# Down-projection of a split-precision decoder kernel: the low parts of the weight panels on GpSimd instead of VectorE

## The chip, the cores and the metric

The kernel runs on one core of one Trainium2 chip. The metric is the device time of one execution in microseconds (us), the median of three runs. The engines are called by their names here and by the profile's short names in its rows: TensorE is PE (its weight loads are PEld), VectorE is DVE, ScalarE is ACT, GpSimd is POOL, and SyncE, which issues most DMAs, is SP.

## The reference, cut to what matters

The program is a decoder trunk of two layers over 256 tokens and a model width of 2048. Per layer it runs a token sublayer (retention heads beside sliding-window attention), a layer norm, and then a channel sublayer, of which the last product is the down-projection:

```python
h = causal_depthwise_conv(x @ w_ffn_up[i], ffn_conv_w[i], ffn_conv_b[i])
gate, up = jnp.split(h, 2, axis=-1)
ffn = (jax.nn.silu(gate) * up) @ w_ffn_down[i]      # (256, 5632) @ (5632, 2048)
ple = (p[i] @ w_ple_proj[i]) * jax.nn.sigmoid(x @ w_ple_gate[i] + b_ple_gate[i])
x = layer_norm(DEEPNORM_ALPHA * x + ffn + ple, ln2_g[i], ln2_b[i])
```

All tensors are float32. Only the down-projection is touched by the change.

## The kernel before, in words

Each float32 operand of a large product is split into two parts that TensorE takes in its rounded float32 format: a high part, which is the rounded value, and a low part, which is the value minus the high part. A product is then the sum of three: high by high, low by high, high by low.

**Weights.** They are streamed from memory in panels of 128 by 2048 elements (1 MB each), through four slots. Panel number `at` uses slot `at % 4`. For each panel, SyncE issues the DMA into `raw` once TensorE has finished with the panel that had the slot before (`load`, semaphore `panels_used`); ScalarE writes the high part `w_hi` (L520, an activation copy, semaphore `hi_split`); VectorE writes the low part `w_lo` as `raw` minus `w_hi` (`split`, L858 and L859, semaphore `panels_split`). `w_lo` lies on the same bytes as `raw`, so the subtraction is in place.

**The down-projection.** `w_ffn_down` makes 44 panels per layer, here called panel 0 to panel 43 of the stage. Panel j is rows 128j to 128j+127 of the weight. Its activations are the 128 by 256 piece j of the gated product, which ScalarE rounds (L820, semaphore `g_hi`) and of which VectorE writes the low part (L1266, semaphore `g_split`), into one of four slots of `xT`. TensorE then does 24 matmuls of 512 columns for each panel: for each of 2 halves of the tokens and 4 banks of PSUM, `w_lo` by the high activations, `w_hi` by the high ones, and `w_hi` by the low ones (`down`, `wide`, `panel`; L1346). It waits for `g_split` and for `panels_split` at the start of a panel. All eight PSUM banks are accumulated over all 44 panels. The last two panels (42 and 43) are done together by `last_pair`, bank by bank: three matmuls of panel 42, then three of panel 43, and so on. Ahead of `last_pair` TensorE waits for all 44 values of `g_split`.

**The order on each engine** is written out by hand. On ScalarE and on VectorE `down_step(j, i)` does one panel of the stage: ScalarE the high part of the weights and of the activations; VectorE the low part of the weights and then of the activations. The first five of these steps lie among what is left of the up-projection's last group of chunks: on VectorE `convolve(half, p, i)`, with p from 0 to 3 (L1203, four of L1214, four of L1214, L1193 and L1225), on ScalarE `begin_conv` (L788, L799, L807). On VectorE, the order from panel 0 on is: step 0, `convolve(0, 3)`, `convolve(1, 0)`, step 1, step 2, `convolve(1, 1)`, step 3, `convolve(1, 2)`, step 4, `convolve(1, 3)`, step 5 and so on to 43. In `convolve`, VectorE waits for its own result (`link`) after every second L1214. After step 43 VectorE takes the residual sums and the statistics of the layer norm (L870, L871), bank by bank.

**GpSimd** has almost nothing to do. It issues the loads of small vectors, and it makes the low part of the first panel of three other stages (`split_entry`, L445), with its own semaphore `entry_split`. After the load of the second layer norm's vectors it has no work until the next layer's first panel. At the very end it scales and shifts one quarter of the output (L508, L510).

Of the kernel before, what the change touches and what calls it, by code (L numbers as in the profile page):

```python
# [7 lines left out]
F32 = mybir.dt.float32  # L8
F32R = mybir.dt.float32r
I32 = mybir.dt.int32  # L10
ALU = mybir.AluOpType
# [22 lines left out]
SLOTS = 4  # L34
# [3 lines left out]
KFF = D_FF // P  # L38
# [22 lines left out]
DOWN_AT = UP_AT + FF_GROUPS * UP_BODY  # L61
PANELS = DOWN_AT + KFF
# [49 lines left out]
def layered(l, per_layer, n):  # L112

    return l * per_layer + n
# [40 lines left out]
def build(nc, a, out):  # L155
    with ExitStack() as ctx:
        def sb(name, shape, dt=F32):
            return ctx.enter_context(nc.sbuf_tensor(name, shape, dt))

        def sem(name):  # L160
            return ctx.enter_context(nc.semaphore(name))
# [6 lines left out]
        w_hi = sb("w_hi", [P, SLOTS, PANEL], F32R)  # L168
        w_lo_at = nc.sbuf_base
        w_lo = sb("w_lo", [P, SLOTS, PANEL], F32R)  # L170
        raw = nc.alloc_sbuf_tensor_at("raw", [P, SLOTS, PANEL], F32, offset=w_lo_at)
# [63 lines left out]
        hi_split = sem("hi_split")  # L235
        panels_split = sem("panels_split")
# [125 lines left out]
        def stand_alone(eng):  # L362

            eng.sem_inc(waits_met, 1)
# [71 lines left out]
        @block.gpsimd  # L436
        def _(pool):
            def everywhere(dst, row, signal):
                pool.dma_start(dst, row.to_broadcast([P, row.shape[1]])).then_inc(signal, 16)

            def split_entry(l, at):

                pool.wait_ge(hi_split, layered(l, PANELS, at + 1))
                stand_alone(pool)
                nc.gpsimd.tensor_tensor(w_lo[:, at % SLOTS, :], raw[:, at % SLOTS, :],  # L445
                                        w_hi[:, at % SLOTS, :].bitcast(F32), ALU.subtract).then_inc(entry_split, 1)

            nc.gpsimd.memset(ident[:, :], 0.0).then_inc(ident_made, 1)
            pool.wait_ge(ident_made, 1)
            nc.gpsimd.affine_select(ident[:, :], ident[:, :], [[-1, P]], ALU.not_equal, 1.0, base=0,  # L450
                                    channel_multiplier=1).then_inc(ident_made, 1)
            for l in range(DEPTH):
                if l:
                    pool.wait_ge(sums_taken, 2 * l)
                else:
                    pool.wait_ge(raw_arrived[1], 16)
                stand_alone(pool)
                if l == 0:
                    pool.dma_start(freq, a["c_freq"].to_broadcast([P, FREQS])).then_inc(freq_loaded, 16)
                    for m in range(M):  # L460
                        pool.dma_start(position[:, m:m + 1],
                                       a["positions"][0, m * P:(m + 1) * P].rearrange("(p o) -> p o", o=1)).then_inc(freq_loaded, 16)
                    pool.dma_start(band[:, :], a["c_band"]).then_inc(consts_loaded, 16)
                pool.dma_start(p_tok, a["p"][l, 0].rearrange("(m p) c -> p m c", p=P)).then_inc(p_loaded, 16)
                everywhere(sinks[:, :], a["attn_sinks"][l:l + 1, :], sinks_loaded)
                if l == 0:
                    for n, name in enumerate(("ln1_g", "ln1_b", "ln2_g", "ln2_b")):
                        for row in range(DEPTH):
                            first = (n * DEPTH + row) * KD
                            pool.dma_start(ln_rows[first:first + KD, :],  # L470
                                           a[name][row].rearrange("(k p) -> k p", p=P)).then_inc(cols_loaded, 16)
                if l:
                    pool.wait_ge(x_applied, 2 * l)
                else:
                    pool.wait_ge(panels_used, SLOTS + 8)
                stand_alone(pool)
                everywhere(vec[:, 0, 0:RET_WIDTH], a["ret_norm_g"][l:l + 1, :], ret_vec_loaded)
                everywhere(vec[:, 0, RET_WIDTH:], a["ret_norm_b"][l:l + 1, :], ret_vec_loaded)
                pool.dma_start(vec[:, 1, 1024:], a["c_decay"]).then_inc(ret_vec_loaded, 16)

                for gated_pair in ret_gated:
                    pool.wait_ge(gated_pair, l + 1)
                stand_alone(pool)
                everywhere(vec[:, 1, :], a["ln1_g"][l:l + 1, :], ln_vec_loaded)
                everywhere(vec[:, 0, :], a["ln1_b"][l:l + 1, :], ln_vec_loaded)
                for k in range(3):
                    pool.dma_start(conv_rows[0:2 * KFF, k, :],
                                   a["ffn_conv_w"][l, k].rearrange("(c f) -> c f", f=P)).then_inc(conv_loaded, 16)
                pool.dma_start(conv_rows[0:2 * KFF, 3, :],
                               a["ffn_conv_b"][l].rearrange("(c f) -> c f", f=P)).then_inc(conv_loaded, 16)  # L490

                pool.wait_ge(ret_transposed, layered(l, 4, 4))
                stand_alone(pool)
                everywhere(ple_bias, a["b_ple_gate"][l:l + 1, :], ple_vec_loaded)
                split_entry(l, GATE_AT)

                pool.wait_ge(x_applied, 2 * l + 1)
                stand_alone(pool)
                everywhere(vec[:, 1, :], a["ln2_g"][l:l + 1, :], ln_vec_loaded)
                everywhere(vec[:, 0, :], a["ln2_b"][l:l + 1, :], ln_vec_loaded)  # L500
                if l < DEPTH - 1:
                    split_entry(l + 1, 0)

            pool.wait_ge(ln_vec_loaded, 32 * 2 * DEPTH)
            pool.wait_ge(ln_normed[0], 4 * 2 * DEPTH - 2)
            stand_alone(pool)
            x = xt[:, 0, 0:1024]
            nc.gpsimd.tensor_tensor(x, x, vec[:, 1, 0:1024], ALU.mult).then_inc(pool_step, 1)  # L508
            pool.wait_ge(pool_step, 1)
            nc.gpsimd.tensor_tensor(x, x, vec[:, 0, 0:1024], ALU.add).then_inc(out_ready_first, 1)  # L510
# [338 lines left out]
        def _(dve):  # L849
# [6 lines left out]
            def split(l, at, i=0, step=0):  # L856

                dve.wait_ge(hi_split, layered(l, PANELS, at + 1) + i * step)  # L858
                tt(w_lo[:, at % SLOTS, :], raw[:, at % SLOTS, :],  # L859
                   w_hi[:, at % SLOTS, :].bitcast(F32), ALU.subtract).then_inc(panels_split, 1)  # L860
# [115 lines left out]
            for l in range(DEPTH):  # L976
# [284 lines left out]

                def down_step(j, i):

                    split(l, DOWN_AT + j, i, 4)
                    dve.wait_ge(g_hi, layered(l, KFF, j + 1) + i * 4)
                    tt(xT_lo[:, j % 4, :], work[:, bass.ds(i * (4 * SEQ) + j * SEQ, SEQ)],  # L1266
                       xT_hi[:, j % 4, :].bitcast(F32), ALU.subtract).then_inc(g_split, 1)

                for j in range(4):
                    if j < 3:  # L1270
                        split(l, DOWN_AT - 4 + j + 1)
                    else:
                        down_step(0, 0)
                    convolve(0, j, FF_GROUPS - 1)

                for j in range(4):
                    if j == 0:
                        convolve(1, 0, FF_GROUPS - 1)
                    down_step(j + 1, 0)
                    if j:  # L1280
                        convolve(1, j, FF_GROUPS - 1, taps=False)
                stand_alone(dve)
                with dve.Fori(1, KFF // 4 - 1) as i:
                    for j in range(4):
                        down_step(j + 1, i)
# [10 lines left out]
            l = DEPTH - 1  # L1296
# [465 lines left out]
```

## Time and profile before

| | |
|---|---|
| median of 3 runs | 2405.74 us (2405.73 to 2406.06) |
| the profiled execution: its own time | 2405.99 us |
| the profiled execution: span from first to last instruction | 2403.9 us |
| mean granted TensorE clock | 0.998 of full speed |
| PE busy | 2392.1 us (100% of the span) |
| DVE busy | 1540.8 us (64%) |
| ACT busy | 1161.1 us (48%) |
| POOL busy | 40.8 us (2%) |

The span is what the trace covers; about 2.1 us of the execution's own time lie outside it. Times in the rows below are us from the start of the span.

### The profile page before, as it was taken

The page shows a single profiled execution, that of the slowest core. Times are in us where ns is not written, and L with a number is a line of the kernel's source. Part 1 is how long each engine was busy: PE and PEld are TensorE (multiplying, and loading weights), DVE is VectorE, ACT ScalarE, POOL GpSimd, SP SyncE. Part 2 cuts the span into 40 slices and gives each one's busy share as a digit, 9 for nine tenths or more (in the row PEclk, how much of TensorE's full clock was granted, in tenths as well). Part 3 has the DMA queues.
Part 4 walks back from the last instruction along what each step waited for, and adds up shares of the span by engine and source line. Part 5 has one row for each costly group of instructions (what it writes and reads, how often), then busy time and mean ns, then how long its engine had stood idle before and what let it go on. Part 6 is the DMA issues. An engine that isn't in the chain of part 4 may idle for free.

```text
span 2403.9 us, 31808 instructions
## 1 busy us (share of the span) xinstructions
PE 2392.1 (100%) x12259; PEld 2030.1 (84%) x12259; DVE 1540.8 (64%) x1554; ACT 1161.1 (48%) x1242; POOL 40.8 (2%) x51
## 2 busy tenths in 40 slices
PE   9999999999999999999999999999999999999998
PEld 8878888888888888888888788888888888888887
DVE  7674658666666766644586746575766766765445
ACT  5554436344554554444465544463554554554444
POOL 1000000000000000000000000000000000000000
PEclk9999999999999999999999999999999999999999
DMA  7545565655555555555565446566555555555553
GB/s 258 197 149 167 182 223 175 227 193 187 184 188 191 192 187 185 191 193 194 178 220 169 158 158 221 178 212 208 185 189 192 191 184 185 190 192 192 192 192 140
DMA packets 181312, 456.13 MB, mean 190 GB/s; under 512 B 7592, under 2 KB 11864, under 8 KB 166144
## 3 DMA queue, kind: packets, MB, share of 16 engines
q1 hardware_dynamic: 178048, 440.43, 54.1%
q0 software_dynamic: 3200, 14.81, 1.7%
q8 instruction: 44, 0.72, 0.1%
q14 instruction: 20, 0.16, 0.0%
HBM read 453.12 MB, written 2.10 MB: 189 GB/s over the span
## 4 chain that ended last, share of the span: by engine, by line
PE 97%; DVE 2%; ACT 1%; issue 0%; POOL 0%; POOLq 0%; DVEq 0%; ACTq 0%
PE ps L1346 49%; PE ps L1318 27%; PE ps L1324 14%; PE ps L1384 3%; PE ps L1366 2%; DVE small L871 1%; DVE xt L870 1%; PE ps L1505 1%; PE ps L1532 1%; PE ps L1560 0%; DVE w_lo L859 0%; ACT scratch L570 0%; ACT w_hi L520 0%; PE ps L1572 0%; PE ps L1570 0%; PE ps L1571 0%
## 5 line engine op out<-in xcount | busy, mean ns | idle before, releaser
L859 DVE TENSOR_TENSOR w_lo<-raw,w_hi 128x2048 fp32r<-128x2048 f32 x412 | 944.0, 2292 | 627.4 <-ACT w_hi L520 625.2
L520 ACT CAST w_hi<-raw 128x2048 fp32r<-128x2048 f32 x415 | 793.7, 1913 | 798.4 <-DMA raw<-in_w_ffn_up 329.7
L1346 PE MATMUL ps<-w_hi,xT 128*128 128x512 f32 (+1 forms) x3584 | 1088.4, 386 | 0.0
L1346 PEld LDWEIGHTS ps<-w_hi,xT 128*128 128x128 f32 x3584 | 668.9, 188 | 133.8
L1346 PE MATMUL ps<-w_lo,xT 128*128 128x512 f32 (+1 forms) x1792 | 697.6, 389 | 0.7 <-DVE xT L1108 0.4
L1318 PE MATMUL ps<-xT,w_hi 128*128 128x512 f32 x2816 | 672.0, 391 | 0.0
L1318 PEld LDWEIGHTS ps<-xT,w_hi 128*128 128x128 f32 x2816 | 517.5, 188 | 100.1
L1346 PEld LDWEIGHTS ps<-w_lo,xT 128*128 128x128 f32 x1792 | 336.7, 188 | 74.6 <-issue 4.8
L1324 PEld LDWEIGHTS ps<-xT,w_lo 128*128 128x128 f32 x2816 | 361.0, 191 | 13.7
L1324 PE MATMUL ps<-xT,w_lo 128*128 128x256 f32 x2816 | 365.3, 283 | 0.0
L1203 DVE TENSOR_TENSOR scratch<-ps,scratch 128x512 f32<-128x512 f32 x88 | 60.9, 692 | 123.2 <-ACT scratch L788 113.1
L788 ACT COPY scratch<-ps 128x512 f32<-128x512 f32 x88 | 47.2, 590 | 184.5 <-PE ps L1318 184.5
L1214 DVE SCALAR_TENSOR_TENSOR work<-scratch,small,work 128x254 f32 (+3 forms) x176 | 77.0, 479 | 6.0 <-DVE work L1214 0.3
L1214 DVE SCALAR_TENSOR_TENSOR scratch<-scratch,small 128x254 f32<-128x254 f32 (+1 forms) x176 | 77.0, 479 | 1.6
L1384 PE MATMUL ps<-w_hi,xT 128*128 128x512 f32 x256 | 63.6, 395 | 0.0
L1225 DVE TENSOR_TENSOR work<-work,scratch 128x1024 f32 (+1 forms) x44 | 53.9, 1225 | 11.9 <-DVE small L1193 9.0
L643 ACT COPY work<-ps 128x512 f32<-128x512 f32 x40 | 21.5, 590 | 72.7 <-PE ps L1346 70.0
L1384 PEld LDWEIGHTS ps<-w_hi,xT 128*128 128x128 f32 x256 | 47.2, 189 | 10.0 <-issue 0.4
L799 ACT ACTIVATE work<-scratch,small 128x256 f32 (+1 forms) x88 | 45.8, 599 | 0.0
L799 ACT ACTIVATE scratch<-scratch,small 128x256 f32<-128x256 f32 x88 | 45.8, 600 | 0.0
L1266 DVE TENSOR_TENSOR xT<-work,xT 128x256 fp32r<-128x256 f32 x88 | 36.9, 419 | 0.0
L820 ACT CAST xT<-work 128x256 fp32r (+1 forms) x88 | 35.1, 399 | 0.0
(145 smaller groups left out, 902.4 us busy)
## 6 DMA issues: line engine op xcount, KB each, us to landing
raw<-in_w_ffn_up SPq DMA_DIRECT2D x176, 1024.0 KB, 5.0
raw<-in_w_ffn_down SPq DMA_DIRECT2D x88, 1024.0 KB, 4.7
raw<-in_w_in SPq DMA_DIRECT2D x83, 1024.0 KB, 5.0
raw<-in_w_out SPq DMA_DIRECT2D x32, 1024.0 KB, 5.1
raw<-in_w_ple_gate SPq DMA_DIRECT2D x32, 1024.0 KB, 5.0
vec<-in_ln_g POOLq DMA_DIRECT2D x4, 1024.0 KB, 6.1
vec<-in_ln_b POOLq DMA_DIRECT2D x4, 1024.0 KB, 8.7
raw<-in_w_ple_proj SPq DMA_DIRECT2D x4, 1024.0 KB, 4.7
```

The lines of the kernel that those rows point to most:

```text
L520: nc.scalar.copy(w_hi[:, at % SLOTS, :], raw[:, at % SLOTS, :]).then_inc(hi_split, 1)
L788: nc.scalar.copy(x_lo_part[:, c:c + 2, :], ps[:, 4 - 4 * half + c:6 - 4 * half + c, SEQ:]).then_inc(x_lo_copied, 1)
L799: last = nc.scalar.activation(dst, summed[:, c, :], ACT.Identity, bias=conv_group[:, 3, half, c:c + 1], scale=conv_group[:, 2, half, c:c + 1])
L859: tt(w_lo[:, at % SLOTS, :], raw[:, at % SLOTS, :], w_hi[:, at % SLOTS, :].bitcast(F32), ALU.subtract).then_inc(panels_split, 1)
L1203: link(tt(summed[:, c:c + 2, :], ps[:, 4 - 4 * half + c:6 - 4 * half + c, 0:SEQ], x_lo_part[:, c:c + 2, :], ALU.add))
L1214: last = stt(dst, summed[:, c, 0:SEQ - back], conv_group[:, 2 - back, half, c:c + 1], dst, ALU.mult, ALU.add)
L1225: link(tt(group, group, tmp[half], ALU.mult))
L1318: done = mm(ps[:, first_bank + c, :], w_hi[:, s, weights(k, c)], x, start=first and k == 0, stop=last and k == 3)
L1324: done = mm(ps[:, first_bank + c, 0:SEQ], w_lo[:, s, weights(k, c)], xT_hi[:, first_chunk + k, :], start=False, stop=False, skip_group_che ...
L1346: done = mm(bank, x, w, start=first and n == 0, stop=last and n == 2)
L1366: return nc.tensor.transpose(dst, src, ident[:, :])
L1384: done = mm(ps[:, 2 + m, :], x[:, 4 * j + c, m * P:(m + 1) * P], w[:, s, c * 512:(c + 1) * 512], start=first and c == 0, stop=last and c == 3)
```

## The change

GpSimd gets a loop over the 44 panels of the down-projection, with the same subtraction that VectorE did. It waits until ScalarE has made the panel's high part (`hi_split`), and until all earlier panels have their low part (`panels_split`); it counts up `panels_split` itself. VectorE's `down_step` loses the call of `split`, and keeps the low part of the activations.

```diff
@@ -498,6 +498,18 @@
                 everywhere(vec[:, 0, :], a["ln2_b"][l:l + 1, :], ln_vec_loaded)
+                def split_down(at, i=0):
+
+                    pool.wait_ge(hi_split, layered(l, PANELS, DOWN_AT + at + 1) + i * 4)
+                    pool.wait_ge(panels_split, layered(l, PANELS, DOWN_AT + at) + i * 4)
+                    stand_alone(pool)
+                    s = (DOWN_AT + at) % SLOTS
+                    nc.gpsimd.tensor_tensor(w_lo[:, s, :], raw[:, s, :], w_hi[:, s, :].bitcast(F32),
+                                            ALU.subtract).then_inc(panels_split, 1)
+
+                with pool.Fori(0, KFF // 4) as i:
+                    for j in range(4):
+                        split_down(j, i)
                 if l < DEPTH - 1:
                     split_entry(l + 1, 0)
@@ -1261,7 +1273,6 @@
                 def down_step(j, i):
 
-                    split(l, DOWN_AT + j, i, 4)
                     dve.wait_ge(g_hi, layered(l, KFF, j + 1) + i * 4)
                     tt(xT_lo[:, j % 4, :], work[:, bass.ds(i * (4 * SEQ) + j * SEQ, SEQ)],
                        xT_hi[:, j % 4, :].bitcast(F32), ALU.subtract).then_inc(g_split, 1)
```

## Rows read from the trace of the kernel before

**Rows 1.** Chain that ended last, layer 0's down stage: start us, us, what.
```profile
959.02 0.60 ACT scratch L788
...
959.74 0.36 DVE scratch L1203
960.10 1.82 ACT w_hi L520
...
961.94 2.29 DVE w_lo L859
964.23 0.35 DVE xT L1266
964.58 0.04 issue
964.62 224.75 PE ps L1346 x990
```

**Rows 2.** Waits of PE, whole span: who waited for whom, total us, times, longest.
```profile
PE ps L1346 <- DVE xT L1108: 0.4, 2, 0.2
PE ps L1346 <- DVE xT L1266: 0.4, 2, 0.2
```

**Rows 3.** Instructions of w_lo on POOL: min/median/max ns, first and last start.
```profile
L445 POOL TENSOR_TENSOR w_lo<-raw,w_hi x3: 4622/4627/4631, 356.8 to 1550.1; 128x2048 fp32r<-128x2048 f32 x3
```

**Rows 4.** Timeline around POOL's first subtraction: start, us, instruction, [idle before <-releaser].
```profile
354.70 1.92 ACT L520 CAST w_hi<-raw 128x2048 fp32r<-128x2048 f32 x1 [3.89 <-DMA raw<-in_w_ple_gate]
356.80 4.63 POOL L445 TENSOR_TENSOR w_lo<-raw,w_hi 128x2048 fp32r<-128x2048 f32 x1 [55.57 <-ACT w_hi L520]
357.72 0.69 DVE L870 SCALAR_TENSOR_TENSOR xt<-xt,ps 128x512 f32<-128x512 f32 x1
358.45 0.69 DVE L871 BATCH_NORM_STATS2 small<-xt 128x6 f32<-128x512 f32 x1
```

**Rows 5.** Timeline, start of layer 0's down stage, ACT, DVE, SP.
```profile
952.31 1.23 DVE L1225 TENSOR_TENSOR work<-work,scratch 128x1024 f32<-128x1024 f32 x1 [0.27 <-DVE small L1193]
...
959.98 1.92 ACT L520 CAST w_hi<-raw 128x2048 fp32r<-128x2048 f32 x1
961.79 0.42 ACT L820 CAST xT<-work 128x256 fp32r<-128x256 f32 x1
962.09 1.93 ACT L520 CAST w_hi<-raw 128x2048 fp32r<-128x2048 f32 x1
966.19 1.92 ACT L520 CAST w_hi<-raw 128x2048 fp32r<-128x2048 f32 x1
967.02 1.79 DVE L1214 SCALAR_TENSOR_TENSOR scratch<-scratch,small 128x255 f32<-128x255 f32 x4
...
969.55 1.92 ACT L520 CAST w_hi<-raw 128x2048 fp32r<-128x2048 f32 x1 [1.15 <-DMA raw<-in_w_ffn_down]
...
964.67 6.31 SPq L376 DMA_DIRECT2D raw<-in_w_ffn_down  x2
```

**Rows 6.** Timeline, start of layer 1's down stage.
```profile
2153.44 1.93 ACT L520 CAST w_hi<-raw 128x2048 fp32r<-128x2048 f32 x1
2158.08 0.50 PE L1346 MATMUL ps<-w_lo,xT 128*128 128x512 f32 x1 [0.17 <-DVE xT L1266]
```

**Rows 7.** Timeline, panel 43 on ACT and DVE, layer 0, then layer 1.
```profile
1182.12 1.91 ACT L520 CAST w_hi<-raw 128x2048 fp32r<-128x2048 f32 x1 [3.19 <-DMA raw<-in_w_ffn_down]
1186.27 0.42 DVE L1266 TENSOR_TENSOR xT<-work,xT 128x256 fp32r<-128x256 f32 x1
1189.40 0.69 DVE L870 SCALAR_TENSOR_TENSOR xt<-xt,ps 128x512 f32<-128x512 f32 x1 [2.71 <-PE ps L1346]
...
2375.66 1.91 ACT L520 CAST w_hi<-raw 128x2048 fp32r<-128x2048 f32 x1 [3.31 <-DMA raw<-in_w_ffn_down]
```

**Rows 8.** Timeline of the tail, POOL beside DVE.
```profile
2393.58 2.34 POOL L510 TENSOR_TENSOR xt<-xt,vec 128x1024 f32<-128x1024 f32 x1
2395.30 0.16 DVE L879 RECIPROCAL small<-small 128x1 f32<-128x1 f32 x1 [0.36 <-ACT small L555]
2395.50 0.44 DVE L880 SCALAR_TENSOR_TENSOR small<-small 128x1 f32<-128x1 f32 x1
```

**Rows 9.** Instructions of L880, whole span: min/median/max ns.
```profile
L880 DVE SCALAR_TENSOR_TENSOR small<-small x8: 159/160/440, 362.7 to 2395.5; 128x1 f32<-128x1 f32 x8
```

**Rows 10.** Stretches of the tail: us, each engine's busy us (instructions), PEclk, DMA, GB/s.
```profile
2392.00:2393.00 1.00, 1.00 (x10) 0.88 (x8) 0.96 (x3) 0.53 (x2) 1.00 (x1) 1.00 0.00 0
2393.00:2394.00 1.00, 0.21 (x2) 0.00 (x0) 0.97 (x3) 1.00 (x4) 0.92 (x2) 1.00 0.03 8
2396.00:2397.00 1.00, 0.99 (x5) 0.65 (x6) 1.00 (x1) 1.00 (x2) 0.00 (x0) 0.65 0.24 94
2397.00:2398.00 1.00, 0.96 (x4) 0.56 (x4) 0.96 (x2) 0.75 (x3) 0.00 (x0) 0.50 0.99 406
```

## The prediction

> **What bounds the kernel now.** The page first: PE is busy for the whole span and every slice of it. So a change can only gain what TensorE waits, and loses what it adds to TensorE's waits. The list of PE's waits then says how much there is to gain from VectorE: 0.4 us on L1266 in two waits, one per layer, and 0.4 us on a line that isn't touched [rows 2]. The chain of waits for layer 0 shows where L1266 counts: at the start of the down stage it runs ScalarE's L788, VectorE's L1203, ScalarE's cast, VectorE's subtraction of panel 1, its xT_lo of panel 1, and then 224.75 us of matmuls in one piece [rows 1]. So in the stage only panel 1 is awaited. From there on TensorE sets the pace: 224.75 us for 990 matmuls is 0.227 us each and 5.45 us for a panel of 24. The 990 are panels 1 to 41 (984) and the six up to the first finished bank of panels 42 and 43. So panel 42 starts at 964.62 + 984 x 0.227 = 1188.0, which fits the first residual sum at 1189.40 [rows 7]. In layer 1 panel 1 starts at 2158.08 [rows 6], panel 42 at 2158.08 + 223.4 = 2381.5.
>
> **The change part by part.**
> VectorE loses 88 subtractions of 2.29 us (one stands in [rows 1]). None of them is on the path but the two of panel 1, so this frees 0.4 us at the most [rows 2].
>
> GpSimd gains 88 subtractions. The same shape took it 4.62 to 4.63 us [rows 3], and it started 0.18 us after the cast's end (354.70 + 1.92 to 356.80) [rows 4]. One takes 4.81 us from the cast, against TensorE's 5.45 us a panel: in the steady state it is hidden. Room in time is there too: the slot of panel 0 is free and its DMA issued at 964.67, and the cast of panel 4 is done at 969.55 + 1.92 = 971.47 [rows 5]; with 4.81 and 0.42 for xT_lo that is 12.0 us from a slot's release, while TensorE comes back to it after three panels, 16.3 us. Two places have no such room.
>
> First, panel 1. Its cast ends at 961.90 [rows 5], as it stood behind L788. GpSimd is done at 961.90 + 4.81 = 966.71. By itself that would let TensorE start at 966.75 and not 964.62: 2.1 us a layer.
>
> Second, the last pair. Its start waits for xT_lo of panel 43, and after three matmuls (0.68 us) for w_lo of 43. The cast of 43 ends at 1184.03 [rows 7]; GpSimd is done at 1188.84, TensorE wants it at 1188.0 + 0.68: 0.2 us with the handover. In layer 1: cast to 2377.57, done 2382.38, wanted 2382.15, 0.3 us.
>
> Now the cost that decides: do GpSimd and VectorE keep each other out? Every xT_lo (L1266) and L1214 and L1225 reads two operands from SBUF, and so does the subtraction. The trace of before has one place where a VectorE instruction with two SBUF operands falls into a GpSimd one: L880 at 2395.50 took 0.44 us and ended at 2395.94, while L510 ended at 2395.92 [rows 8]. The seven others took 0.16 [rows 9]. The reciprocal just before, with one operand, took 0.16 as everywhere [rows 8], and L870 (one operand in PSUM) and L871 lie beside a GpSimd subtraction at their usual 0.69 [rows 4]. I read this as: such an instruction is held until GpSimd's ends. It is one row, so the bounds are none (the sums above, 2.1 + 0.2 or 0.3 a layer) and complete exclusion. I take exclusion.
> The Trainium skill says the same more generally (SBUF — State Buffer, section Who interferes with whom): VectorE and GpSimd share one port pair under an exclusive lock, a VectorE instruction with two SBUF inputs contends with a GpSimd one that reads SBUF, and the one that comes later is blocked for the whole of the other. The row agrees as far as one row can. By that rule the change is worse than the busy times suggest; it doesn't say who is next when both queue, which is where my cases part.
>
> With exclusion, panel 1: xT_lo is ready at 962.21 (L820 [rows 5]), after GpSimd has begun, so it runs 966.71 to 967.13, TensorE starts at 967.2: 2.6 us, in layer 1 (cast to 2155.37 [rows 6]) also 2.6. Last pair: xT_lo of 43 ends at 1188.84 + 0.42 = 1189.26 against 1188.0, 1.3 us with the handover; layer 1 2382.80 against 2381.5, 1.35. In the steady state 4.81 + 0.42 = 5.23 < 5.45, still hidden.
>
> Between the two lies the backlog. Behind panel 1, VectorE has eight L1214 (four in 1.79 [rows 5]), L1225 (1.23 [rows 5]), xT_lo of 2, 3 and 4; GpSimd has panels 2, 3 and 4 cast or nearly. I write S for GpSimd's subtractions and x for xT_lo. My rule: VectorE's instructions with no wait for its own result between them keep together, and at each such wait (after every second L1214, after L1225) GpSimd takes its turn. Then:
> S1 to 966.7; x1, x2, two L1214 to 968.3; S2 to 972.95. Panel 1 ran 967.2 to 972.6; panel 2 starts 973.0, wait 0.4.
> Two L1214 to 973.9; S3 to 978.5; x3 to 978.9. Panel 2 ended 978.4; panel 3 starts 979.0, wait 0.5.
> Two L1214 to 979.8; S4 to 984.4; two L1214 to 985.3; S5 to 990.0; only then x4, to 990.4. Panel 3 ended 984.4; wait 6.0.
> L1225 to 991.6; S6 to 996.2; x5 to 996.6. Panel 4 ended 995.9; wait 0.8. Then x6, S7 to 1001.6, before panel 5 ends at 1002.1: level.
> Sum of a layer 2.6 + 0.4 + 0.5 + 6.0 + 0.8 + 1.3 = 11.6 us, both 23.2. The profiled execution took 2405.99 us with span 2403.9, 0.25 above the median. 2405.99 + 23.2 = 2429.2, and 2429 from the median.
>
> The clock: after its last dense microsecond (2392 to 2393) TensorE was mostly idle, and the granted clock went from 2.4 GHz (1.00) to 1.2 GHz (0.50) between 2396 and 2397 [rows 10]. A wait of 6 us may do the same, and matmuls then take twice the time. How long it stays low under dense work no row shows; below it is nothing, above half of some 6 us a layer, 3 us, and what is lost there GpSimd catches up, so waits behind it shrink. I take 0, the nearest to what the backlog gives back, and keep +6 us for the range.
>
> GpSimd's small loads before the stage are issued long before it, and split_entry for layer 1 comes after panel 43, with its cast later still. SP's loads wait only for TensorE. VectorE's entry into layer 1 waits for panel 43's subtraction, which is before the first bank it sums. All nothing.
>
> **The rivals.**
> A: exclusion, but VectorE goes on until its queue is really empty. For: the gaps between linked L1214 are too short to see in the row (four in 1.79). Then x1 to the last L1214 run 966.7 to 971.2, S2 971.2 to 975.8, panel 2 waits 3.3; x4 and L1225 then S3 to 982.0, panel 3 waits 0.7; S4 to 986.7 is in time. 2.6 + 3.3 + 0.7 + 1.3 = 7.9 a layer, +15.9, 2422.
> B: strict turns, one VectorE instruction for each S. x2 at 972.1 is in time; then S3, S4, S5, S6 (its slot is free at 978.1, cast by 985.2) with one L1214 behind each, and x3 is done at 992.9 where panel 2 ended at 978.1: 14.8. 2.6 + 14.8 + 1.3 = 18.7 a layer, +37.5, 2443. Against: neighbouring VectorE instructions overlap by 0.03 in the row of four, so no gap for GpSimd.
> C: GpSimd becomes the bound. Its round is 0.18 + 4.63 + 0.42 = 5.23, 0.22 below TensorE's. If each subtraction is a tenth longer in company (5.09), the round is 5.69 and 40 panels lose 0.24 each: 9.6 a layer, +19 on top of A or of my case, 2442 to 2448. Against: 4.62 to 4.63 in all three rows, with VectorE and ScalarE at work.
> D, on the other side, not slower as far as can be measured: no exclusion, L880 was stretched by chance. Then 2.1 + 0.2 and 2.1 + 0.3, +4.7, 2410.5. This is decided by whether L1266 keeps its 0.42 us beside a subtraction; for no loss at all the subtraction would have to be done by 964.6, in 2.5 us. Against: L880 ends with L510 to 0.02 us.
>
> **How the numbers follow.** My case 0.37, A 0.25, B 0.12, C 0.11, D 0.12, anything else 0.03. What a measurement of this kernel can tell from no change is about 0.2%, 4.8 us. D lies on that line and gives most of "same", 0.09; faster has nothing behind it but 0.4 us of wait, 0.01; slower 0.90. The range runs from D's value to 2446, which takes in B and my case with the slow clock; beyond it lie part of C and part of the rest.
>
> **What would show it.** After the change: PE's waits have a line for POOL's w_lo and a longer one for L1266, at panels 1 to 5 and at the last pair, and none between. L1266 has a median near 4.6 to 5 us where it had 0.42, each ending just behind a POOL subtraction: that is exclusion; 0.42 everywhere is D. The greatest wait is at panel 4 and about 6 us (mine), at panel 2 and about 3 us (A), at panel 3 and about 15 us (B). In C POOL is busy without gaps to the end and PE waits at every panel. PEclk is below 1.00 in the slices that hold 960 to 1000 and 2165 to 2195 if the clock falls. I am wrong if TensorE waits less than 3 us in a stage, or if the time is below 2408.

## The result and the profile after

The changed kernel took 2438.14 us (median of 4 runs, 2435.96 to 2440.89) against 2405.73: a ratio of 1.0135, 95% interval 1.0123 to 1.0148. It is 32.4 us slower. The forecast was 2429 in a range of 2410 to 2446: slower was right, and the size was short by 9 us. The profiled execution is the slowest of the four, 2440.89 us with a span of 2438.9, 35.0 more than the span of before; the rows below account for these 35.0.

The page, its first part and the waits of PE (who waited for whom: total us, times, longest):

```profile
PE 2399.5 (98%) x12259; PEld 2034.1 (83%) x12259; DVE 1721.6 (71%) x1466; ACT 1161.1 (48%) x1242; POOL 446.2 (18%) x139
```

```profile
PE ps L1357 <- DVE xT L1277: 27.7, 6, 12.9
...
PE ps L1357 <- DVE xT L1120: 0.4, 2, 0.2
```

This answers to [rows 2]: L1346 of before is L1357 now, L1266 is L1277, and L1214 is L1226. The wait for xT_lo went from 0.4 us to 27.7, so 27.3 of the 35.0 are TensorE standing still. PE's busy time is 7.4 us larger for the same 12259 matmuls (2399.5 against 2392.1): most of that is matmuls that ran slower, as the stretches below show. The two make 34.7.

The six waits for xT_lo, from the timeline of PE in both layers (start, us, instruction, [idle before it]): panel 1, panel 3, the last pair of layer 0, then the same of layer 1.

```profile
967.28 0.50 PE L1357 MATMUL ps<-w_lo,xT 128*128 128x512 f32 x1 [2.57 <-DVE xT L1277]
991.37 0.79 PE L1357 MATMUL ps<-w_lo,xT 128*128 128x512 f32 x1 [12.92 <-DVE xT L1277]
1207.85 0.50 PE L1357 MATMUL ps<-w_lo,xT 128*128 128x512 f32 x1 [1.32 <-DVE xT L1277]
2180.61 0.50 PE L1357 MATMUL ps<-w_lo,xT 128*128 128x512 f32 x1 [2.57 <-DVE xT L1277]
2200.53 0.80 PE L1357 MATMUL ps<-w_lo,xT 128*128 128x512 f32 x1 [7.15 <-DVE xT L1277]
2416.43 0.50 PE L1357 MATMUL ps<-w_lo,xT 128*128 128x512 f32 x1 [1.13 <-DVE xT L1277]
```

All six are for VectorE's small subtraction, and none for GpSimd's large one. The list of L1277's rows says why (min/median/max ns), beside the group of GpSimd's subtractions:

```profile
L1277 DVE TENSOR_TENSOR xT<-work,xT x88: 418/4655/4873, 949.8 to 2411.6; 128x256 fp32r<-128x256 f32 x88
```

```profile
L507 POOL TENSOR_TENSOR w_lo<-raw,w_hi 128x2048 fp32r<-128x2048 f32 x88 | 405.4, 4607 | 1159.3 <-ACT w_hi L532 1158.0 <-POOL w_lo L507 1.4
```

An instruction of 0.42 us lasts 4.66, as long as the GpSimd subtraction it meets. The timeline of POOL and DVE around panel 3 of layer 0 shows the queue that forms:

```profile
962.37 4.58 POOL L507 TENSOR_TENSOR w_lo<-raw,w_hi 128x2048 fp32r<-128x2048 f32 x1 [8.01 <-ACT w_hi L532]
962.50 9.52 DVE L1277 TENSOR_TENSOR xT<-work,xT 128x256 fp32r<-128x256 f32 x2 [0.93 <-ACT xT L832]
967.11 4.63 POOL L507 TENSOR_TENSOR w_lo<-raw,w_hi 128x2048 fp32r<-128x2048 f32 x1 [0.17 <-POOL w_lo L507]
971.91 4.61 POOL L507 TENSOR_TENSOR w_lo<-raw,w_hi 128x2048 fp32r<-128x2048 f32 x1 [0.17 <-POOL w_lo L507]
971.94 18.91 DVE L1226 SCALAR_TENSOR_TENSOR scratch<-scratch,small 128x255 f32<-128x255 f32 x4
976.69 4.55 POOL L507 TENSOR_TENSOR w_lo<-raw,w_hi 128x2048 fp32r<-128x2048 f32 x1 [0.18 <-POOL w_lo L507]
981.41 4.51 POOL L507 TENSOR_TENSOR w_lo<-raw,w_hi 128x2048 fp32r<-128x2048 f32 x1 [0.17 <-POOL w_lo L507]
986.09 4.49 POOL L507 TENSOR_TENSOR w_lo<-raw,w_hi 128x2048 fp32r<-128x2048 f32 x1 [0.17 <-POOL w_lo L507]
990.89 0.42 DVE L1277 TENSOR_TENSOR xT<-work,xT 128x256 fp32r<-128x256 f32 x1
991.24 1.78 DVE L1226 SCALAR_TENSOR_TENSOR scratch<-scratch,small 128x255 f32<-128x255 f32 x4
```

GpSimd runs six subtractions with 0.17 us between them, and VectorE gets one instruction through behind each of them: xT_lo of panel 1, of panel 2, and then one L1226 four times, 18.91 us where the four took 1.79 [rows 5]. Only when GpSimd has nothing more to do (990.58; panel 7's slot isn't free, since TensorE stands at panel 3) does VectorE run on: xT_lo of panel 3 at 990.89, in its usual 0.42, and the next four L1226 in 1.78. TensorE starts panel 3 at 991.37.

The slow matmuls, from the stretches of the same time (us, busy of each engine, PEclk, DMA, GB/s):

```profile
983.00:985.00 2.00, 0.00 (x0) 0.00 (x0) 2.00 (x1) 1.69 (x1) 2.00 (x1) 0.62 0.00 0
991.00:997.00 6.00, 5.63 (x13) 4.46 (x14) 4.31 (x9) 0.00 (x0) 0.00 (x0) 0.50 0.01 3
997.00:999.00 2.00, 2.00 (x10) 1.56 (x9) 0.00 (x0) 0.00 (x0) 0.00 (x0) 0.97 0.00 0
...
2182.00:2184.00 2.00, 2.00 (x6) 1.52 (x6) 2.00 (x1) 0.97 (x1) 2.00 (x1) 0.50 0.18 74
```

During the long wait the granted clock falls to 1.2 GHz (0.50), and it is still there for 5.7 us after TensorE is back at work at 991.37, which costs half of that. The last row is of layer 1, behind a wait of only 2.57 us: there it fell too. The start times of the six waits say what this cost. Panels 1 and 2 took 11.2 us in layer 0 (967.28 to the wait that ends at 991.37) and 12.8 in layer 1, and panels 3 to 41 took 215.2 and 214.8 us, where 39 panels at 5.45 are 212.5. That is 1.6 + 2.7 + 2.3 = 6.6 of the 7.4 us.

### The profile page after: what moved, and what is told of

Read it like the earlier page. It is cut to its first block, busy times and chain, and to the rows that moved or that the text cites. A ratio compares the mean times of both kernels' runs of the same rounds, so it can differ in the third digit from the quotient of the medians.

```text
span 2438.9 us, 31980 instructions
## 1 busy us (share of the span) xinstructions
PE 2399.5 (98%) x12259; PEld 2034.1 (83%) x12259; DVE 1721.6 (71%) x1466; ACT 1161.1 (48%) x1242; POOL 446.2 (18%) x139
## 4 chain that ended last, share of the span: by engine, by line
PE 94%; DVE 4%; ACT 1%; DMA 0%; issue 0%; POOL 0%; SPq 0%; POOLq 0%; DVEq 0%; ACTq 0%
PE ps L1357 47%; PE ps L1329 26%; PE ps L1335 14%; PE ps L1395 3%; PE ps L1377 2%; DVE xT L1277 1%; DVE scratch L1226 1%; DVE small L883 1%; DVE xt L882 1%; PE ps L1516 1%; PE ps L1543 0%; PE ps L1571 0%; DMA raw<-in_w_ffn_down 0%; ACT w_hi L532 0%; ACT scratch L582 0%
## 5 line engine op out<-in xcount | busy, mean ns | idle before, releaser
L1357 PE MATMUL ps<-w_hi,xT 128*128 128x512 f32 (+1 forms) x3584 | 1093.3, 387 | 0.0
L871 DVE TENSOR_TENSOR w_lo<-raw,w_hi 128x2048 fp32r<-128x2048 f32 x324 | 742.2, 2291 | 410.4 <-ACT w_hi L532 408.0
L1357 PEld LDWEIGHTS ps<-w_hi,xT 128*128 128x128 f32 x3584 | 672.0, 189 | 134.8
L1357 PE MATMUL ps<-w_lo,xT 128*128 128x512 f32 (+1 forms) x1792 | 700.9, 391 | 28.0 <-DVE xT L1277 27.7
L507 POOL TENSOR_TENSOR w_lo<-raw,w_hi 128x2048 fp32r<-128x2048 f32 x88 | 405.4, 4607 | 1159.3 <-ACT w_hi L532 1158.0
L1277 DVE TENSOR_TENSOR xT<-work,xT 128x256 fp32r<-128x256 f32 x88 | 377.4, 4292 | 79.5 <-ACT xT L832 78.5
L1357 PEld LDWEIGHTS ps<-w_lo,xT 128*128 128x128 f32 x1792 | 338.3, 189 | 104.4 <-DVE xT L1277 30.2
L1226 DVE SCALAR_TENSOR_TENSOR scratch<-scratch,small 128x254 f32<-128x254 f32 (+1 forms) x176 | 111.4, 675 | 1.6
L1226 DVE SCALAR_TENSOR_TENSOR work<-scratch,small,work 128x254 f32 (+3 forms) x176 | 77.0, 480 | 6.0 <-DVE work L1226 0.6
L1237 DVE TENSOR_TENSOR work<-work,scratch 128x1024 f32 (+1 forms) x44 | 53.9, 1225 | 11.9 <-DVE small L1205 9.0
```

What stands on the lines that cost most here:

```text
L507: nc.gpsimd.tensor_tensor(w_lo[:, s, :], raw[:, s, :], w_hi[:, s, :].bitcast(F32), ALU.subtract).then_inc(panels_split, 1)
L871: tt(w_lo[:, at % SLOTS, :], raw[:, at % SLOTS, :], w_hi[:, at % SLOTS, :].bitcast(F32), ALU.subtract).then_inc(panels_split, 1)
L1226: last = stt(dst, summed[:, c, 0:SEQ - back], conv_group[:, 2 - back, half, c:c + 1], dst, ALU.mult, ALU.add)
L1237: link(tt(group, group, tmp[half], ALU.mult))
L1357: done = mm(bank, x, w, start=first and n == 0, stop=last and n == 2)
```

## The experiments

Two theories stood at first. **Strict turns:** a VectorE instruction with two SBUF operands is held until the running GpSimd subtraction ends, and one of them gets through per subtraction. **GpSimd is late:** its own backlog at 4.8 us a panel makes the wait, and the long rows on VectorE are a symptom. The kernels e1 to e4 ran on one chip and e5 to e7 on another, each beside the kernel before, which took 2405.58 us and 2405.92 us there (medians of 14 runs).

**e1_no_taps** takes away the eight L1226 that stand between the xT_lo of panels 2 to 4, four behind panel 2 and four behind panel 3, and so leaves out a part of the convolution.

```diff
                     down_step(j + 1, 0)
-                    if j:
+                    if j == 3:
                         convolve(1, j, FF_GROUPS - 1, taps=False)
```

> The changed kernel without the eight L1214 (here L1226) of the last group's second half in each down stage (convolve(1, 1) and convolve(1, 2)): this leaves part of the last group's convolution out. Theory 'strict turns' (a VectorE instruction with two SBUF operands is held until the running GpSimd subtraction ends, and one goes through for each subtraction): nothing stands between xT_lo of panels 2, 3 and 4, so the waits at panel 3 (12.9 and 7.2 us) and the slow clock behind them go; what is left is 2.57 at panel 1 and 1.1 to 1.3 at the last pair per layer, 7.6 us in all, 2413.5 us. Rival 'GpSimd is late' (the long wait is GpSimd's own backlog of panels 2 to 6, and the held VectorE is a symptom): the backlog is the same, so a wait of several us stays at panels 2 to 4, and the time stays above 2425.

Measured: 2417.5 us (2416.65 to 2418.41), ratio 1.0051, interval 1.0034 to 1.0068. The waits of PE and the row of the largest in layer 0:

```profile
PE ps L1357 <- DVE xT L1277: 7.6, 4, 2.6
```

```profile
966.91 0.50 PE L1357 MATMUL ps<-w_lo,xT 128*128 128x512 f32 x1 [2.57 <-DVE xT L1277]
```

The waits are exactly those of strict turns: four, 7.6 us, none at panels 2 to 4, though GpSimd has the same backlog. So the long wait was made by L1226 in the queue, and "GpSimd is late" fails. Of the eight, the four behind panel 2 are those that stood ahead of the long wait in the rows above. The time is 4 us above the expected 2413.5. In the profile the span is 10.7 over that of before; 7.2 is more waiting, and 2.2 is in PE's busy time (2394.3 against 2392.1); the last 1.3 stay open. A stretch behind the 2.57 us wait of layer 0 shows where the 2.2 come from:

```profile
968.00:970.00 2.00, 2.00 (x7) 1.57 (x6) 2.00 (x1) 0.89 (x2) 2.00 (x1) 0.57 0.32 131
```

The expectation had no slow clock in it behind a wait of 2.57 us.

**e2_one_operand** is e1 with one SBUF operand less in xT_lo, which is also another kind of instruction: a reduction in place of a subtraction.

```diff
-                    tt(xT_lo[:, j % 4, :], work[:, bass.ds(i * (4 * SEQ) + j * SEQ, SEQ)],
-                       xT_hi[:, j % 4, :].bitcast(F32), ALU.subtract).then_inc(g_split, 1)
+                    nc.vector.reduce_max(xT_lo[:, j % 4, :],
+                                         work[:, bass.ds(i * (4 * SEQ) + j * SEQ, SEQ)].unsqueeze(2),
+                                         AX_X).then_inc(g_split, 1)
```

> As e1_no_taps, and xT_lo is made by a reduction over an axis of length one, which reads only the activations and not the high part (the low part then holds the whole value: part of the computation is changed). Same number of VectorE instructions, one SBUF operand each. Theory 'strict turns, by two operands': it is no longer held, about 0.4 us in each of 88 and not 4.7; panel 1 then waits for GpSimd's w_lo alone, 2.1 us a layer, the last pair 0.2 to 0.3: 4.7 us in all, 2410.5. Rival 'anything on VectorE that touches SBUF is held': durations stay at 4.7 and the time equals that of e1_no_taps, 2413.5.

Measured: 2414.27 us (2412.41 to 2417.09), ratio 1.0038, interval 1.0024 to 1.0052. The rows of xT_lo, and PE's waits:

```profile
L1277 DVE TENSOR_REDUCE xT<-work x88: 419/420/423, 949.4 to 2384.1; 128x256 fp32r x72, 128x256 fp32r<-128x256 f32 x16
```

```profile
PE ps L1358 <- POOL w_lo L507: 5.0, 3, 2.4
...
PE ps L1358 <- DVEq L925: 0.3, 1, 0.3
```

The same size of work on VectorE beside the same GpSimd subtractions now takes 0.42 us every time. So not every touch of SBUF is held. TensorE waits for GpSimd's w_lo, 2.4 us at panel 1 and about 0.3 at the last pair: 5.3 us. The profiled execution is the fastest of the five (2412.41 us), and its clock fell only in layer 1, behind the wait of 2.39 us there (0.50 from 2164 to 2166); behind the same wait in layer 0 it stayed at 1.00 (968 to 970). What made the slowest of the five take 2417.09 was not profiled.

**e6_copy** is e1 with a plain copy for xT_lo, which too has one SBUF operand.

```diff
-                    tt(xT_lo[:, j % 4, :], work[:, bass.ds(i * (4 * SEQ) + j * SEQ, SEQ)],
-                       xT_hi[:, j % 4, :].bitcast(F32), ALU.subtract).then_inc(g_split, 1)
+                    nc.vector.tensor_copy(xT_lo[:, j % 4, :],
+                                          work[:, bass.ds(i * (4 * SEQ) + j * SEQ, SEQ)]).then_inc(g_split, 1)
```

> As e2_one_operand (no L1226 of the last group's second half, low part of the activations without its subtraction), but xT_lo is made by a plain copy of the float32 activations, one SBUF operand. Theory 'two tensor operands are what is held': as in e2, L1277 0.42 us or less, panel 1 waits 2.4 for GpSimd, 2414 us. Rival 'a copy takes GpSimd's port too': The Trainium skill (SBUF — State Buffer, section Who interferes with whom) lists copies among the instructions that can contend with GpSimd. The next sentences do without it. Held as in e1, L1277's median is 4.3 to 4.7 us, the wait at panel 1 is 2.57 for VectorE, and 1.2 at the last pair: 2417.5.

Measured: 2415.69 us (2413.21 to 2416.43), ratio 1.0038, interval 1.0023 to 1.0052.

```profile
L1277 DVE CAST xT<-work x88: 280/4525/4737, 949.1 to 2386.5; 128x256 fp32r x72, 128x256 fp32r<-128x256 f32 x16
```

```profile
961.78 4.57 POOL L507 TENSOR_TENSOR w_lo<-raw,w_hi 128x2048 fp32r<-128x2048 f32 x1 [8.10 <-ACT w_hi L532]
961.91 4.80 DVE L1277 CAST xT<-work 128x256 fp32r<-128x256 f32 x2 [0.94 <-ACT xT L832]
...
975.99 1.21 DVE L1237 TENSOR_TENSOR work<-work,scratch 128x1024 f32<-128x1024 f32 x1
...
976.10 5.58 POOL L507 TENSOR_TENSOR w_lo<-raw,w_hi 128x2048 fp32r<-128x2048 f32 x1 [0.18 <-POOL w_lo L507]
```

The rival is right: a copy of one operand, 0.28 us by itself, is held as the subtraction is. "Two tensor operands are what is held" was too narrow. The time can't tell here, as it lies between the two expected values; the rows do. That copies can contend with GpSimd is stated by the Trainium skill (SBUF — State Buffer, section Who interferes with whom), and this trace agrees, with 4525 ns against 280.

The second fence shows two things more. One instruction for each subtraction is not the rule for copies: the first two, of panels 1 and 2, took 4.80 us together, so both were through soon after GpSimd's subtraction of panel 1 had ended (at 966.35; its next began at 966.52). The same two as subtractions of 0.42 us took 9.52. The gap is 0.17 us in both kernels, so how many get through seems to depend on how short they are; no run varies that by itself. And it went the other way once in each layer, here in layer 0: VectorE's L1237 began first, at 975.99, and the GpSimd subtraction that came 0.11 us later lasted 5.58 us where the others took 4.6. It holds both ways; who comes first goes first.

**e3_quarters** makes a turn shorter, with all the work kept.

```diff
-                    nc.gpsimd.tensor_tensor(w_lo[:, s, :], raw[:, s, :], w_hi[:, s, :].bitcast(F32),
-                                            ALU.subtract).then_inc(panels_split, 1)
+                    for c in range(4):
+                        cols = slice(c * 512, (c + 1) * 512)
+                        last = nc.gpsimd.tensor_tensor(w_lo[:, s, cols], raw[:, s, cols],
+                                                       w_hi[:, s, cols].bitcast(F32), ALU.subtract)
+                    last.then_inc(panels_split, 1)
```

> The changed kernel with each GpSimd subtraction cut into four of 512 columns, nothing left out. Strict turns: a turn is about 1.3 us (a quarter of 4.6, and 0.17 between) and not 4.8. Four L1214 then hold xT_lo of panel 3 for 5 us and not 19, which the lead of the activations covers, so the long wait goes; a whole panel takes GpSimd about 5.2, so panel 1 waits 2.8 and the last pair 0.8 a layer, and some tenths at panel 2 or 3: 7 to 9 us in all, 2413 to 2415. L1277's median near 1.2. Rival 'GpSimd is late': it is later still by 0.5 us a panel, so the time goes above the changed kernel's, 2440 or more.

Measured: 2423.67 us (2423.13 to 2424.16), ratio 1.0074, interval 1.0058 to 1.0091; 14.5 us faster than the changed kernel's median. The rows of xT_lo, PE's waits, and four rows of GpSimd, the first two at the start of layer 0's stage and the others at its end:

```profile
L1280 DVE TENSOR_TENSOR xT<-work,xT x88: 425/1316/1584, 949.8 to 2394.8; 128x256 fp32r<-128x256 f32 x88
```

```profile
PE ps L1360 <- POOL w_lo L509: 8.4, 5, 3.3
PE ps L1360 <- DVEq L928: 3.8, 1, 3.8
```

```profile
979.93 5.98 POOL L509 TENSOR_TENSOR w_lo<-raw,w_hi 128x512 fp32r<-128x512 f32 x4 [0.18 <-POOL w_lo L509]
986.08 5.22 POOL L509 TENSOR_TENSOR w_lo<-raw,w_hi 128x512 fp32r<-128x512 f32 x4 [0.17 <-issue]
...
1186.96 5.30 POOL L509 TENSOR_TENSOR w_lo<-raw,w_hi 128x512 fp32r<-128x512 f32 x4 [0.17 <-issue]
1192.53 4.96 POOL L509 TENSOR_TENSOR w_lo<-raw,w_hi 128x512 fp32r<-128x512 f32 x4 [0.26 <-issue]
```

xT_lo is held 1.3 us and not 4.7, and the wait of 12.9 us is gone: the length of a turn is the length of one GpSimd instruction. "GpSimd is late" wanted 2440 or more and fails again. My size was off by 9 us: a panel took GpSimd 5.2 us plus 0.2 between two panels, 5.4, against TensorE's 5.45, and up to 5.98 while VectorE had work. With so little room a lag from the first panels isn't made up, and at the last pair of layer 0 TensorE waits 3.8 us, until panel 43 is done (1192.53 + 4.96 = 1197.49, TensorE at 1197.54). The waits are 12.2 us in all where 7 to 9 were expected. The rest of the miss is the clock, which the expectation had at nothing: PE's busy time is 2398.3 us, 6.2 above that of before, and behind panel 1's wait of 3.33 us in layer 1 the clock was 1.2 GHz for the next 6 us (0.50 from 2172 to 2178).

**e4_middle** and **e5_start_only** divide the stage. In e4 GpSimd has panels 9 to 39 and VectorE the rest; in e5 GpSimd has panels 0 to 8 and VectorE 9 to 43. The core of e4:

```diff
-                with pool.Fori(0, KFF // 4) as i:
+                with pool.Fori(2, KFF // 4 - 2) as i:
                     for j in range(4):
-                        split_down(j, i)
+                        split_down(j + 1, i)
+                for j in range(3):
+                    split_down(j + 1, KFF // 4 - 2)
...
-                def down_step(j, i):
+                def down_step(j, i, own=True):
 
+                    if own:
+                        split(l, DOWN_AT + j, i, 4)
```

> VectorE keeps the low parts of panels 0 to 8 and 40 to 43, GpSimd takes panels 9 to 39; nothing left out. All theories that put the loss at the two ends of the stage: GpSimd's round (4.6 + 0.2) fits TensorE's 5.45 us, L1277 is held 4.6 us there and nobody waits, so the time is that of the kernel before, 2405.2 to 2406.5. Rival 'GpSimd becomes the bound or slows others in the steady state': 31 panels lose up to 0.2 each in two layers, 2410 or more.

> The complement of e4_middle in the start: GpSimd takes panels 0 to 8 of each down stage, VectorE keeps 9 to 43, nothing left out. Strict turns: the whole loss but that of the last pair sits in the first panels: waits of 2.57 and 12.9 or 7.2 us at panels 1 and 3, the slow clock behind them (2 to 3 us), none at the last pair (2.45 less in both layers): 2433 to 2438 us. Rival 'the loss needs the steady state too' (GpSimd's lag is carried through the stage): a good part of it is gone, 2425 or less.

Measured: e4 2405.87 us (2405.52 to 2406.34), ratio 1.0001, interval 0.9991 to 1.0011. e5 2437.5 us (2436.84 to 2437.7), ratio 1.0131, interval 1.0114 to 1.0147. The rows of xT_lo in e4, and the list of PE's waits in e4 and then in e5:

```profile
L1281 DVE TENSOR_TENSOR xT<-work,xT x88: 417/4652/4770, 951.5 to 2379.6; 128x256 fp32r<-128x256 f32 x88
```

```profile
PE ps L1367 <- DVE xT L1281: 0.4, 2, 0.2
```

```profile
PE ps L1362 <- DVE xT L1278: 25.0, 4, 12.8
```

The two long ones of e5 in the timeline of PE, panel 3 of layer 0 and of layer 1:

```profile
986.80 0.79 PE L1362 MATMUL ps<-w_lo,xT 128*128 128x512 f32 x1 [7.06 <-DVE xT L1278]
...
2198.13 0.79 PE L1362 MATMUL ps<-w_lo,xT 128*128 128x512 f32 x1 [12.84 <-DVE xT L1278]
```

In e4 most xT_lo are held 4.65 us and TensorE waits for them no longer than before, 0.4 us in all: held time off the path is free. 31 of 44 panels on GpSimd cost nothing that the times can show, and e5, with nine of them, costs 31.6 us of the 32.4. The place is the start of the stage.

e5 also shows what sets the size of the long wait. There it is layer 0 that has the short one, 7.06, and layer 1 the long one, 12.84, the reverse of the changed kernel. The clock behind panel 1's wait goes with it. In e5, layer 0 and then layer 1:

```profile
969.00:971.00 2.00, 2.00 (x6) 1.54 (x6) 2.00 (x1) 1.61 (x1) 2.00 (x1) 0.50 0.00 0
...
2176.00:2178.00 2.00, 2.00 (x10) 1.63 (x10) 2.00 (x1) 1.41 (x1) 2.00 (x1) 1.00 0.00 0
```

In the changed kernel it is 1.00 in layer 0 (969 to 971, where the wait is 12.92) and 0.50 in layer 1 (2182 to 2184, where it is 7.15). Where the clock fell behind panel 1, TensorE ended panels 1 and 2 later (in the changed kernel 12.8 us after the start of panel 1 and not 11.2), so the slots of panels 5 and 6 came free later and GpSimd stood idle 0.48 us before panel 5 and 0.82 before panel 6, where in layer 0 it went on after 0.17. In the first of these gaps VectorE got an L1226 through in its usual time, and in the second xT_lo of panel 3: three turns and not four, 14.77 us for the four L1226 and not 18.91. The two rows of GpSimd, in layer 1 of the changed kernel:

```profile
2195.05 4.68 POOL L507 TENSOR_TENSOR w_lo<-raw,w_hi 128x2048 fp32r<-128x2048 f32 x1 [0.48 <-ACT w_hi L532]
2200.56 4.72 POOL L507 TENSOR_TENSOR w_lo<-raw,w_hi 128x2048 fp32r<-128x2048 f32 x1 [0.82 <-ACT w_hi L532]
```

A slower TensorE made a shorter wait. Four layers in two kernels fit this; it was not made to happen by itself.

**e7_alternate** is e4 with the even ones of panels 9 to 39 back on VectorE.

```diff
-                    for j in range(4):
+                    for j in (0, 2):
                         split_down(j + 1, i)
...
-                    if own:
+                    if own or j % 2 == 0:
+                        if not own:
+                            dve.wait_ge(panels_split, layered(l, PANELS, DOWN_AT + j) + i * 4)
                         split(l, DOWN_AT + j, i, 4)
```

> As e4_middle, but of panels 9 to 39 GpSimd takes the odd ones and VectorE the even ones, so VectorE's 2.29 us subtraction may meet GpSimd's. Each pair of panels has 4.6 + 2.3 + 0.8 us of work with two SBUF operands in 10.9 us of TensorE's time, so nobody waits on TensorE: 2405.3 to 2406.5 us. Theory 'one-sided' (only VectorE is held; GpSimd's rows stay at 4.5 to 4.63 us, as in the changed kernel): all 32 GpSimd rows at 4.6. Rival 'who comes first holds it': where VectorE's subtraction runs first GpSimd's is longer, up to 4.6 + 2.2 us in the row.

Measured: 2405.6 us (2405.14 to 2406.21), ratio 0.9999, interval 0.9989 to 1.0009. All 32 GpSimd rows are 4.60 to 4.63 us long. That doesn't favour "one-sided", because the rival was not put to the test. The semaphores of this kernel keep the two kinds of subtraction apart, each waiting until the panel before is done: in the rows from 999 to 1060 VectorE's 2.29 us subtraction always came after GpSimd's had ended. e6's row of 5.58 us settles that question the other way.

No version beat the kernel before, and none could by much: TensorE's waits for VectorE in the down stage were 0.4 us in all [rows 2].

## Why the prediction was right or wrong

- **No gain from relieving VectorE:** right. Nothing on the path was VectorE's but 0.4 us [rows 1, 2], and e4 and e7 are level with the kernel before.
- **Exclusion, read from the one long row of L880** [rows 8, 9]: right, shown by the 88 rows of L1277 (median 4.66 us where 0.42 was usual) and by e2. As to which instructions, it was too narrow by the copy (e6).
- **Panel 1, 2.6 us a layer:** measured 2.57 twice. **Last pair, 1.3 and 1.35:** measured 1.32 and 1.13.
- **Steady state hidden** (4.81 and 0.42 against 5.45): right, by e4. Rival C did not occur (its lower end should have read 2441: 2405.74 + 15.9 + 19.2), and D is ruled out by the same 88 rows and by e2 against e1.
- **The backlog:** the part of the stage and the cause (L1214 queued between the xT_lo, with GpSimd's panels behind one another) were right; the rule of turns was the step that failed. "VectorE's instructions with no wait for its own result between them keep together" gave 0.4, 0.5, 6.0 and 0.8 us at panels 2 to 5. In their place stood one wait at panel 3, of 12.92 in one layer and 7.15 in the other: strict turns, which was rival B with a chance of 0.12. xT_lo of panels 1 and 2 have no wait for each other's result and yet took 9.52 us together. I had argued against B that neighbours on VectorE overlap by 0.03 us; the overlap doesn't keep GpSimd out. The greatest wait was to be at panel 4 with 6 us; it was at panel 3.
- **Rival B's own 14.8 us at panel 3** was too large by 1.9 in layer 0: 1.6 because GpSimd did not lose time to VectorE's short instructions (its rows follow each other at 4.7 to 4.8 us, and I had added 0.42 to each round), and 0.3 because panel 2 ended later, at 978.45. In layer 1 it was too large by 7.7, and B had no reason for the other 5.8: the fourth turn did not come there (4.1 us), and panel 2 ended 1.6 us later still, both behind the slow clock.
- **The clock at zero:** this failed too. PE's busy time rose by 7.4 us, and I had put at most 6 in the range. In one layer of two the clock fell behind a wait of 2.57 us already, and behind both long ones. The profile of before had only the tail to show it [rows 10].

In numbers: the backlog was forecast at 2 x 7.7 = 15.4 us and measured at 12.92 + 7.15 = 20.1; the clock was forecast at 0 and measured at 7.4; the ends of 2.6 and 1.3 a layer at 7.8 and measured at 7.6. That is 23.2 forecast and 35.1 measured, less the 0.4 us of waits that had been there. That the time still lies in the range is owed to rival B and the slow clock, for which the range had been drawn wide; my own case, at 2429, had neither. Both misses went the same way, so nothing cancelled.

## What to carry to other kernels

Before moving elementwise work to an idle GpSimd, look for what VectorE does beside it: by these runs each VectorE subtraction, multiply-add and float32 copy in SBUF can last as long as the GpSimd instruction it meets, and where GpSimd's instructions follow each other without a pause those of 0.42 us and more got through one at a time. That is free where the results are wanted late (e4: 62 subtractions moved, 2405.87 us) and dear where a queue of short VectorE instructions stands ahead of an awaited one (e5: 18 moved, 2437.5 us). Count the instructions in that queue and multiply by the length of one GpSimd instruction: that is the most the queue took here (four, 18.9 us), and less where GpSimd paused (14.8). Cut the GpSimd instruction if the product is on the path (e3), while leaving it room in its round. Putting the awaited xT_lo ahead of the L1226 on VectorE was not tried.

## What the runs showed of the hardware

- A reduction over an axis of length one, with one SBUF operand, was never held beside GpSimd (419 to 423 ns in 88 rows), while a copy of the same operand was (median 4525 ns, 280 at the least).
- GpSimd is held too when VectorE comes first: 5.58 us for a subtraction of 4.6, behind a VectorE instruction that ended at 977.20.
- A stop of TensorE of 2.57 us, in the middle of dense work, was followed by the clock of 1.2 GHz in some cases (2182 to 2184 in the changed kernel) and not in others (969 to 971). The length of the stop did not decide it alone: behind 2.39 us it fell in layer 1 of e2, and behind 3.35 us in layer 0 of e3 it stayed at 1.00 (968 to 972).
- Four GpSimd instructions of 512 columns took 5.22 us where one of 2048 took 4.6: 0.2 us for each more.
